# Moving the first block's gate projection into the second iteration, behind the second block's value products, with the third block loaded ahead of the gate weights

## Chip, cores and metric

The kernel runs on the 8 NeuronCores of one Trainium2 chip. Every core works on one prompt sequence of 2048 tokens and on 16 of the 128 sample rows, all with the same weights. The metric is the device time of the slowest core in microseconds; a profiled execution gives, for each core, the span from its first to its last instruction. Names used below: TensorE (PE in the profile, PEld for its weight loads), VectorE (DVE), ScalarE (ACT), GpSimd (POOL), SyncE (SP). A granted clock of 1.00 is TensorE's upper level of 2.4 GHz, 0.50 its lower one of 1.2 GHz.

## What is computed

One layer of a decoder trunk, and a final norm. The part that matters here is the first third, the mixer:

```
h = rmsnorm(x, norm_mix_g)
u, q, k, v, gate, f_low = split(h @ w_in)
pool_out = pool_mixer(u)                       # windowed means minus token, per-group linear map
log_f = log_sigmoid(f_low @ w_forget_up + b_forget) / 16
o, state = gla(q, k, v, log_f)                 # causal recurrence, 4 heads
o = rmsnorm(o, gla_norm_g) * silu(gate)        # the gate projection is h @ w_in[gate columns]
x = x + concat(pool_out, o) @ w_out
```

After it come cross attention over 256 memory tokens (whose keys and values for the prompt are computed from a normalised memory) and an MLP of 4096 hidden channels with squared ReLU. The samples pass through the same layer with a state and a cache of their own.

## The kernel before

Everything is held feature-major: 128 partitions, 8 chunks of the 1024 features, tokens along the free axis. The mixer works on 8 blocks of 256 tokens. The five engines each have a program of their own, written out by hand; an engine runs its instructions strictly in that order and waits on semaphores, which `S.inc(name, key)` and `S.at(name, key)` tie together. PSUM has a ring of six banks for most tiles, and `take` waits until the tile that had the bank six takes earlier has been read.

The names of the pieces, with block b: `n(b)` sums of squares for the norm (after ScalarE's squares `sqr_x(b)`; `root_x(b)` makes rstd; VectorE's `h(b)` writes the normalised block into hT, of which there are two), `fl(b)` and `z(b)` the low-rank forget gate (ScalarE's `gate_exp` and VectorE's `scan` and ScalarE's `decays` follow), `qk`, `u`, `v`, `g` the projections, `kt` the transposes of the keys, `sc`, `st`, `o` the recurrence, `ep` the sums for the head norm, `fold` a product that puts the pooling map into the output weights wout (once, in iteration 0), `wo` the output projection, `mem_norm` and `mem_proj` the memory's norm and projections.

TensorE's loop (L591 to L660) runs an iteration b from -1 to 6: it works on the recurrence of block b and on the projections of block nx = b + 1, in the order sc(b), qk(nx), st(b), n(b+2), u(nx), o(b), v(nx,0), ep(b), v(nx,1), then in iteration 0 eight folds and mem_norm, then kt(nx), g(nx), wo(b) with fl(b+2) and z(b+2) in between. Iteration -1 has only qk(0), u(0), v(0), kt(0), g(0), fl(1), z(1). The other engines' loops have the same order.

What hangs on g(0), the gate projection of the first block:
- ScalarE's `g(b, j)` writes Silu of it into sg. Silu is in another table than exponential and logarithm, so the profile shows an ACT_TABLE_LOAD ahead of it and one behind it.
- GpSimd's `gain_gates(b)` multiplies sg by the gain; it waits for both Silu of block b. `gates(b)` multiplies rst2 (the head norm's reciprocal root, from ScalarE's `ep`) by sg. In the profile the first is the instruction of L1673 and the second that of L1668. In GpSimd's program the order from the start is: loads, `pooled_rows(0)`, `keep_u(0)`, the load of w_km, and then for each b: `gain_gates(b)`, `pooled_rows(b+1, (0, 1))`, `gates(b)`, `pooled_rows(b+1, (2, 3))`, `keep_u(b+1)`.
- VectorE's `mixed(b, c)` multiplies the recurrence's output by rst2 and waits for `gates(b)`; in iteration 0 its copies of the folded wout come right behind, and TensorE's seventh fold needs the bank of the first, which VectorE reads. VectorE's `h(b)` waits for g(b-2), because it overwrites the hT that g read; it stands ahead of `mixed`.
- ScalarE's copy of `u(b)` into uT waits for `keep_u(b-1)` (named u_kept), which saves the last 16 columns of the block before.

Loads at the start: SyncE loads the blocks of x in turn, each after the one before has landed (x0, x1, x2, then the memory tokens memT, then x3). GpSimd issues the weights: wfl, wfu, wq; after x0 wk and idb; after x1 wu_, wv, wg, id16, sel4; after x2 wout. `wu__57`, `xT<-w_km` and `xT<-w_vm` in the rows are wu_, wkm and wvm.

Of the kernel before, what the change touches and what calls it, by code (L numbers as in the profile page):

```python
# [110 lines left out]
def write_program(counts, final):  # L111
# [47 lines left out]
    with ExitStack() as top:  # L159
        S = Signals(nc, top, counts, final)  # L160
# [189 lines left out]
        def pe_program(e):  # L350
            p = Engine(e)

            def take(key, of=ring):
                of.take(key)
                before = counts.before[key]
                if before is not None:
                    p.wait_ge(*S.free(before))
                return tile(key)
# [6 lines left out]
            def fm_pair(key, w, col, h):  # L365

                ps = take(key)
                for j in range(2):
                    i = mms(ps[:, j * BLK:(j + 1) * BLK], [w[:, k, col + j * 128:col + (j + 1) * 128] for k in range(8)], [h[:, k, :] for k in range(8)])
                i.then_inc(*S.inc("ps_full", key))  # L370
# [25 lines left out]
            def g(b, j):  # L396
                p.wait_ge(*S.at("w_g", 0))
                fm_pair(("g", b, j), wg, j * 256, hT[b % 2])
# [7 lines left out]
            def v(b, tt):  # L406
                ps = take(("v", b, tt))
                p.wait_ge(*S.at("w_v", 0))
                mms(ps[:, :], [hT[b % 2][:, k, tt * 128:(tt + 1) * 128] for k in range(8)], [wv[:, k, :] for k in range(8)]).then_inc(
                    *S.inc("ps_full", ("v", b, tt)))  # L410
# [180 lines left out]
            for b in range(-1, NBLK - 1):  # L591
                nx = b + 1
                i0, ni = PIECES.get(b, (0, 0))
                if b >= 0:
                    sc(b, 0)
                    sc(b, 1)
                qk(nx)
                if b >= 0:
                    st(b, 0)
                    st(b, 1)  # L600
                if 0 <= b < NBLK - 2:
                    n(b + 2)
                u(nx, 0)
                if b >= 0:
                    o(b, 0)
                u(nx, 1)
                if b >= 0:
                    o(b, 1)
                if ni:
                    s_outer(i0)  # L610
                v(nx, 0)
                if b >= 0:
                    ep(b, 0)
                    ep(b, 1)
                if ni:
                    s_outer(i0 + 1)
                v(nx, 1)
                if ni:
                    s_read(i0)
                if b == 0:  # L620
                    for gi in range(4):
                        fold(gi, 0)
                        fold(gi, 1)
                    mem_norm()
                kt(nx)
                if b == NBLK - 2:
                    take(("n2", 0))
                    sums(("n2", 0), sq2x, NB, range(4))
                if ni > 2:
                    s_outer(i0 + 2)  # L630
                if b == 3:
                    s_low()
                g(nx, 0)
                g(nx, 1)
                if b == 3:
                    s_proj()
                if ni:
                    s_read(i0 + 1)
                if b >= 0:
                    wo(b, 0)  # L640
                if b + 2 < NBLK:
                    fl(b + 2)
                if b >= 0:
                    wo(b, 1)
                if ni > 2:
                    s_read(i0 + 2)
                if b >= 0:
                    wo(b, 2)
                if b + 2 < NBLK:
                    z(b + 2)  # L650
                if b >= 0:
                    wo(b, 3)
                if b == 0:
                    mem_proj("mk", wkm)
                if b == 1:
                    mem_proj("mv", wvm)
                if b == 2:
                    make_A()
                    s_norm()
# [78 lines left out]
            b = NBLK - 1  # L738
# [120 lines left out]
        def act_program(e):  # L859
            a = Engine(e)  # L860

            def take(key):
                a.wait_ge(*S.at("ps_full", key))
                return tile(key)
# [67 lines left out]
            def g(b, j):  # L932
                ps = take(("g", b, j))
                if b:
                    a.wait_ge(*S.at("rg", b - 1))
                act(sg[:, 2 * j:2 * j + 2, :], ps[:, :].rearrange("p (h t) -> p h t", h=2), AF.Silu).then_inc(*S.inc("ps_out_act", ("g", b, j)))
# [86 lines left out]
            for b in range(-1, NBLK - 1):  # L1023
                nx = b + 1
                i0, ni = PIECES.get(b, (0, 0))
                if 0 <= b < NBLK - 2:
                    sqr_x(b + 2)
                    root_x(b + 2)
                if b == NBLK - 2:
                    a.wait_ge(*S.at("ps_full", ("g", b, 1)))  # L1030
                    a.wait_ge(*S.at("ps_out_dve", ("wo", 1, 3)))
                    sqr2(("n2", 0), 0, (0, 1), sq2x)
                if b >= 0:
                    state_bf(b, 0)
                u(nx, 0)
                if b >= 0:
                    osquare(b, 0)
                u(nx, 1)
                if b >= 0:
                    state_bf(b, 1)  # L1040
                    osquare(b, 1)
                if b == NBLK - 2:
                    a.wait_ge(*S.at("ps_out_dve", ("k", nx)))
                    sqr2(("n2", 0), 0, (2, 3), sq2x)
                v(nx, 0)
                if ni:
                    s_cast(i0)
                if b >= 0:
                    ep(b, 0)
                    ep(b, 1)  # L1050
                v(nx, 1)
                if ni:
                    s_cast(i0 + 1)
                    s_read(i0)
                if b == NBLK - 2:
                    root2(0)
                if b == 0:
                    a.wait_ge(*S.at("memT", 0))
                    sqr("m", memT[:], ("n", 2))
                    for gi in range(4):  # L1060
                        ps = take(("fold", gi, 1))
                        e.copy(out=wout[:, gi, 512:1024], in_=ps[:, :]).then_inc(*S.inc("ps_out_act", ("fold", gi, 1)))
                    ps = take("nm")
                    a.wait_ge(*S.at("hT", 2))
                    root("nm", ps[:, 0:256], rstd[:], 1024.0)
                if b == 3:
                    s_low()
                g(nx, 0)
                g(nx, 1)
                if b == 3:  # L1070
                    s_proj()
                if ni:
                    s_read(i0 + 1)
                if ni > 2:
                    s_cast(i0 + 2)
                if b + 2 < NBLK:
                    fl(b + 2)
                if ni > 2:
                    s_read(i0 + 2)
                if b + 2 < NBLK:  # L1080
                    gate_exp(b + 2)
                    decays(b + 2)
                if b == 0:
                    for i in range(4):
                        mem_out("mk", i)
                if b == 1:
                    for i in range(4):
                        mem_out("mv", i)
                if b == 2:
                    for i in range(4):  # L1090
                        a.wait_ge(*S.at(f"stg_out{i}", "mv"))
                        a.wait_ge(*S.at("mvT", i))
                    for i in range(1, 16, 2):
                        ps = take(("A", i))
                        e.copy(out=A[:, i // 2, 512:1024], in_=ps[:, :]).then_inc(*S.inc("ps_out_act", ("A", i)))
                    a.wait_ge(*S.at("xs", 0))
                    act(sqs[:], xT[:, :, T:TT], AF.Square).then_inc(*S.inc("sq", "s"))
                    ps = take("sn")
                    root("sn", ps[:, 0:NS], rstds[:], 1024.0)
# [42 lines left out]
            b = NBLK - 1  # L1142
# [480 lines left out]
        def pool_program(e):  # L1623
            g_ = Engine(e)

            def load(dst, src, name, key=0):
                e.dma_start(out=dst, in_=src).then_inc(*S.dma(name, key))  # L1627
# [63 lines left out]
            g_.wait_ge(*S.at("x1", 0))  # L1691
            load(wu_[:], wi_u, "w_u")
            load(wv[:], wi_v, "w_v")
            load(wg[:], wi_g, "w_g")
            load(id16[:], c_ident[0:16, 0:16], "w_id16")
            load(sel4[:], c_sel4, "w_sel4")
            g_.wait_ge(*S.at("x2", 0))
            load(wout[:], w_out, "w_out")
            pooled_rows(0, range(4))
            keep_u(0)  # L1700
# [1 line left out]
            for b in range(NBLK - 1):  # L1702
                nx = b + 1
# [158 lines left out]
```

## Time and profile before

| | |
|---|---|
| median of 3 runs | 987.38 us (985.06 to 987.54) |
| profiled execution | 983.59 us |
| its span, slowest core (7) | 982.1 us |
| spans of the 8 cores | 975.5 to 982.1 us |
| busy, TensorE | 906.5 us (92%) |
| busy, VectorE / ScalarE / GpSimd | 429.2 / 455.2 / 174.8 us |
| DMA | 85.75 MB, mean 87 GB/s |

The page of the profile gives busy times, the span in 40 slices, the DMA queues, the chain of work that ended last, and the costliest groups of instructions. A timeline row is: start in us from the span's start, duration in us, engine, line of the kernel, operation, output and inputs by the program's names, shape, how many instructions were merged (x8), and in square brackets how long the engine had been idle before and what ended that. A weight load (PEld) overlaps a matmul. The line is often that of a helper: L362 is the loop of matmuls that nearly all pieces of TensorE use, L867 ScalarE's activation, L1285 VectorE's scalar_tensor_tensor, so tiles name the piece better than lines.

### The profile page before, as it was taken

To read this page: it belongs to the slowest core of one execution; us is meant where nothing else is said; L and a number is where in the kernel's file an instruction comes from. 1 tells how busy PE (TensorE), PEld (TensorE's weight loads), DVE (VectorE), ACT (ScalarE), POOL (GpSimd) and SP (SyncE) were. 2 spreads that over 40 slices of the span, in tenths; PEclk is the share of its full clock that TensorE was granted. 3 is DMA by queue.
4 is the path that set the end of the run, shared out by engine and by line. 5 is a ranking of instruction groups with operands and counts; after the bars stand their busy time and mean duration, and the time that the engine had idled before them with its cause. 6 is when DMAs were issued, how large, how long until landed. Compare 5 with 4: busy or idle time off the path is not lost.

```text
span 982.1 us, 17016 instructions; the slowest of 8 cores (975.5 to 982.1 us)
## 1 busy us (share of the span) xinstructions
PE 906.5 (92%) x5911; PEld 530.8 (54%) x5911; DVE 429.2 (44%) x980; ACT 455.2 (46%) x805; POOL 174.8 (18%) x231
## 2 busy tenths in 40 slices
PE   2778998989896999999999999999999999999995
PEld 1557786767574543333334556555566556555563
DVE  2245565575766259575684222222221222223345
ACT  3254555535463556666557333333335334335542
POOL 2274535545654000000010000000000000000000
PEclk9888999998797999999999999999999999999998
DMA  8996451402115576566769502350052300001112
GB/s 189 191 175 114 126 108 24 151 1 66 55 35 88 90 161 181 132 153 169 194 126 160 102 1 36 52 86 1 1 86 39 48 1 1 1 1 76 76 77 119
DMA packets 27891, 85.75 MB, mean 87 GB/s; under 512 B 4224, under 2 KB 12704, under 8 KB 22816
## 3 DMA queue, kind: packets, MB, share of 16 engines
q0 software_dynamic: 9280, 42.03, 26.8%
q1 hardware_dynamic: 18528, 42.63, 13.0%
q8 instruction: 50, 0.82, 0.3%
q14 instruction: 33, 0.27, 0.1%
HBM read 113.34 MB, written 13.34 MB: 129 GB/s over the span
## 4 chain that ended last, share of the span: by engine, by line
PE 84%; DVE 5%; DMA 4%; ACT 3%; issue 3%; POOL 1%; DVEq 0%; ACTq 0%; POOLq 0%; SPq 0%
PE ps L362 78%; DMA xT<-xp 2%; DMA wv<-wi_v 2%; PE ps L583 2%; ACT sq L867 1%; PE ps L703 1%; DVE hT L1285 1%; POOL rst L1668 1%; ACT ez L867 1%; PE ps L830 1%; ACT rst L867 1%; DVE hm L1285 1%; DVE S L1285 1%; PE ps L723 0%; ACT L867 0%
## 5 line engine op out<-in xcount | busy, mean ns | idle before, releaser
L362 PE MATMUL ps<-a,wdn 128*128 128x452 bf16 (+1 forms) x1280 | 227.6, 337 | 0.0
L362 PE MATMUL ps<-hfT,wup 128*128 128x452 bf16 (+1 forms) x1280 | 227.4, 338 | 0.1
L1608 DVE TENSOR_TENSOR xT<-ps,xT 128x452 f32<-128x452 f32 (+1 forms) x160 | 93.9, 587 | 297.2 <-PE ps L362 297.1
L362 PEld LDWEIGHTS ps<-a,wdn 128*128 128x128 bf16 x1280 | 124.1, 97 | 100.3
L362 PEld LDWEIGHTS ps<-hfT,wup 128*128 128x128 bf16 x1280 | 124.9, 98 | 98.7 <-issue 0.6
L867 ACT ACTIVATE rr<-ps 128x452 f32<-128x452 f32 (+1 forms) x160 | 82.2, 514 | 204.2 <-PE ps L362 203.9
L867 ACT ACTIVATE a<-rr 128x452 bf16<-128x452 f32 (+1 forms) x160 | 87.8, 549 | 15.0 <-ACT rr L867 0.4
L362 PE MATMUL ps<-hm,A 128*128 128x512 bf16 x256 | 60.4, 391 | 7.7 <-DVE hm L1285 7.7
L362 PE MATMUL ps<-ex,B 128*128 128x512 bf16 x256 | 60.8, 380 | 0.6 <-DVE ex L1497 0.6
L1285 DVE SCALAR_TENSOR_TENSOR junk<-Kt,qb 128x256 bf16<-128x256 f32 x128 | 45.5, 420 | 11.2 <-DMA Kt<-ck 6.2
L867 ACT ACTIVATE sq<-xT 128x1024 bf16<-128x1024 f32 (+1 forms) x38 | 45.1, 1224 | 4.5 <-DMA xT<-xp 4.4
L362 PEld LDWEIGHTS ps<-hm,A 128*128 128x128 bf16 x256 | 24.4, 100 | 41.5 <-issue 16.2
L867 ACT ACT_TABLE_LOAD x17 | 21.8, 1283 | 45.1 <-PE ps L389 15.3
L362 PE MATMUL ps<-pl,wout 128*128 128x256 bf16 x256 | 39.0, 275 | 2.7 <-DVE mixO L1359 2.7
L1365 DVE TENSOR_TENSOR xT<-ps,xT 128x512 f32<-128x512 f32 x32 | 21.9, 685 | 44.4 <-PE ps L362 44.4
L362 PE MATMUL ps<-wv,hT 128*128 128x512 bf16 x128 | 36.3, 437 | 5.3 <-DMA wv<-wi_v 3.2
L1285 DVE SCALAR_TENSOR_TENSOR hT<-xT,gn,rstd 128x256 bf16<-128x256 f32 x64 | 36.0, 632 | 10.6 <-ACT rstd L867 10.6
L362 PEld LDWEIGHTS ps<-ex,B 128*128 128x128 bf16 x256 | 22.7, 98 | 30.8 <-issue 7.2
L1504 DVE TENSOR_TENSOR xT<-ps,xT 128x512 f32<-128x512 f32 x32 | 21.9, 687 | 39.1 <-PE ps L362 39.0
L362 PE MATMUL ps<-mixO,wout 128*128 128x256 bf16 x256 | 38.8, 275 | 0.0
L1627 POOL DMA_DIRECT2D wup<-w_up x8 | 4.2, 529 | 185.0 <-PE ps L362 175.9
L1627 POOL DMA_DIRECT2D Vb<-cv x16 | 8.5, 533 | 157.2 <-PE ps L362 157.2
(212 smaller groups left out, 1157.2 us busy)
## 6 DMA issues: line engine op xcount, KB each, us to landing
Kt<-ck SPq DMA_DIRECT2D x16, 1024.0 KB, 6.9
xT<-xp SPq DMA_DIRECT2D x8, 1024.0 KB, 8.3
Vb<-cv POOLq DMA_DIRECT2D x16, 512.0 KB, 8.2
wup<-w_up POOLq DMA_DIRECT2D x8, 1024.0 KB, 13.2
wdn<-w_down POOLq DMA_DIRECT2D x8, 1024.0 KB, 17.1
y_p<-yH SPq DMA_DIRECT2D x8, 904.0 KB, 3.8
wout<-w_out POOLq DMA_DIRECT2D x1, 2048.0 KB, 19.9
xT<-w_km POOLq DMA_DIRECT2D x1, 2048.0 KB, 19.9
```

The lines of the kernel that those rows point to most:

```text
L362: i = e.matmul(out, lhsT=lhs[k], rhs=rhs[k], start=k == 0, stop=k == len(lhs) - 1)
L583: i = e.matmul(ps[:, 0:n_], lhsT=ones_bf[:], rhs=sqb[qq % len(sqb)][:, c, 0:n_], start=qq == 0 and c == 0, stop=qq == 3 and c == 1)
L703: e.matmul(ps[:, :], lhsT=id16[:, s:s + 1].broadcast_to([16, 128]), rhs=qs_bf[:, half * 512:(half + 1) * 512], start=True, stop=True).then ...
L830: i = e.matmul(ps[:, 0:n_], lhsT=ones_bf[:], rhs=sq4[b][:, c, 0:n_], start=c == 0, stop=c == 7)
L867: return e.activation(out=out, in_=in_, func=func, **kw)
L1285: return e.scalar_tensor_tensor(out=out, in0=in0, scalar=scalar, in1=in1, op0=op0, op1=op1, **kw)
L1365: e.tensor_tensor(out=xv, in0=ps[:, :].rearrange("p (c t) -> p c t", c=2), in1=xv, op=ALU.add).then_inc(*S.inc("ps_out_dve", ("wo", b, j)))
L1504: e.tensor_tensor(out=xv, in0=ps[:, :], in1=xv, op=ALU.add).then_inc(*S.inc("ps_out_dve", ("out", b, ct)))
L1608: e.tensor_tensor(out=xv, in0=ps[:, 0:n_], in1=xv, op=ALU.add).then_inc(*S.inc("ps_out_dve", ("dn", p_, b, ct)))
L1627: e.dma_start(out=dst, in_=src).then_inc(*S.dma(name, key))
L1668: e.tensor_tensor(out=rst2[:], in0=rst2[:], in1=sg[:], op=ALU.mult).then_inc(*S.inc("rg", b))
```

## The change

Three programs get a new order; nothing is computed differently. The gate projection of block 0 is not issued in iteration -1 but in iteration 0, after v(1, 1) on TensorE and after the copy of v(1, 1) on ScalarE (there ahead of the squares of the memory tokens and the copies of the folds). VectorE's and GpSimd's loops stay as they are. On GpSimd's queue the wait for x2 moves up, ahead of the issues of wg, id16 and sel4, so that these three come after the third block has landed, still ahead of wout.

```diff
@@ TensorE, loop over b
                 v(nx, 1)
+                if b == 0:
+                    g(0, 0)
+                    g(0, 1)
                 if ni:
                     s_read(i0)
...
                 if b == 3:
                     s_low()
-                g(nx, 0)
-                g(nx, 1)
+                if b >= 0:
+                    g(nx, 0)
+                    g(nx, 1)
@@ ScalarE, loop over b
                 if b == 0:
+                    g(0, 0)
+                    g(0, 1)
                     a.wait_ge(*S.at("memT", 0))
                     sqr("m", memT[:], ("n", 2))
...
-                g(nx, 0)
-                g(nx, 1)
+                if b >= 0:
+                    g(nx, 0)
+                    g(nx, 1)
@@ GpSimd, loads
             load(wu_[:], wi_u, "w_u")
             load(wv[:], wi_v, "w_v")
+            g_.wait_ge(*S.at("x2", 0))
             load(wg[:], wi_g, "w_g")
             load(id16[:], c_ident[0:16, 0:16], "w_id16")
             load(sel4[:], c_sel4, "w_sel4")
-            g_.wait_ge(*S.at("x2", 0))
             load(wout[:], w_out, "w_out")
```

## Rows read from the trace of the kernel before

**Rows 1.** Spans and granted clock of the cores: core 0 and the slowest.

```profile
...
core 0: 980.4 us, clock 0.977
...
core 7: 982.1 us, clock 0.969
...
```

**Rows 2.** The page, chain that ended last, shares of the span by line.

```profile
...
PE ps L362 78%; DMA xT<-xp 2%; DMA wv<-wi_v 2%; PE ps L583 2%; ACT sq L867 1%; PE ps L703 1%; DVE hT L1285 1%; POOL rst L1668 1%; ACT ez L867 1%; PE ps L830 1%; ACT rst L867 1%; DVE hm L1285 1%; DVE S L1285 1%; PE ps L723 0%; ACT L867 0%
...
```

**Rows 3.** Timeline of core 7, 0 to 60 us: start, duration, engine, what, [idle before].

```profile
...
21.08 0.55 POOL L1627 DMA_DIRECT2D wg<-wi_g  x1
...
45.11 3.66 PE L362 MATMUL ps<-hT,wg 128*128 128x256 bf16 x32
...
47.10 1.28 ACT L867 ACT_TABLE_LOAD   x1 [1.37 <-PE ps L362]
...
48.39 1.09 ACT L867 ACTIVATE sg<-ps 128x512 f32<-128x512 f32 x2
...
48.69 1.04 PE L362 MATMUL ps<-hT,wfl 128*16 128x256 bf16 x8
...
50.84 1.28 ACT L867 ACT_TABLE_LOAD   x1 [0.66 <-PE ps L389]
...
52.14 0.60 ACT L867 ACTIVATE ez<-ps 128x512 f32<-128x512 f32 x1
...
```

**Rows 4.** Timeline of core 7, TensorE, 54 to 84 us.

```profile
...
58.98 1.87 PE L362 MATMUL ps<-sq,ones_bf 128*128 128x256 bf16 x8 [3.80 <-ACT sq L867]
60.65 3.62 PE L362 MATMUL ps<-hT,wu__57 128*128 128x256 bf16 x16
...
68.58 0.60 PE L456 MATMUL ps<-osq,ones_bf 128*128 128x256 bf16 x4
...
70.75 1.24 PE L464 MATMUL ps<-wout,wpT 128*128 128x512 bf16 x5
...
76.55 1.01 PE L464 MATMUL ps<-wout,wpT 128*128 128x512 bf16 x2 [3.69 <-DVE wout L1459]
...
```

**Rows 5.** Timeline of core 7, GpSimd, 56 to 100 us.

```profile
...
58.62 0.24 POOL L1663 COPY uT<-uT 128x64 f32<-128x64 f32 x1
...
60.13 1.90 POOL L1673 TENSOR_TENSOR sg<-sg,glag 128x1024 f32<-128x1024 f32 x1
65.20 0.95 POOL L1649 TENSOR_TENSOR tA<-uT 128x271 f32<-128x271 f32 x1 [3.18 <-ACT uT L924]
...
68.19 0.64 POOL L1649 TENSOR_TENSOR tA<-uT 128x271 f32<-128x271 f32 x1
...
70.76 0.72 POOL L1659 TENSOR_TENSOR pl<-tB,tA 128x256 bf16<-128x256 f32 x1
72.06 2.35 POOL L1668 TENSOR_TENSOR rst<-rst,sg 128x1024 f32<-128x1024 f32 x1 [0.58 <-ACT rst L867]
...
```

**Rows 6.** Timeline of core 7, ScalarE, 56 to 100 us.

```profile
...
64.41 0.59 ACT L924 COPY uT<-ps 128x512 f32<-128x512 f32 x1 [2.22 <-PE ps L362]
...
67.46 0.60 ACT L867 ACTIVATE osq<-ps 128x512 bf16<-128x512 f32 x1
...
71.76 0.57 ACT L930 CAST vbf<-ps 128x512 bf16<-128x512 f32 x1
...
```

**Rows 7.** Timeline of core 7, VectorE, 56 to 100 us.

```profile
...
63.60 3.79 DVE L1285 SCALAR_TENSOR_TENSOR hT<-xT,gn,rstd 128x256 bf16<-128x256 f32 x8
74.51 1.29 DVE L1359 TENSOR_TENSOR mixO<-ps,rst 128x512 bf16<-128x512 f32 x2 [7.12 <-POOL rst L1668]
...
```

**Rows 8.** Stretches of core 7, TensorE: busy time, granted clock, DMA share, GB/s.

```profile
...
76.50:81.00 4.50, 4.45 (x22) 0.50 0.13 25
...
```

**Rows 9.** Timeline of core 0, TensorE, 40 to 84 us.

```profile
...
48.63 3.65 PE L362 MATMUL ps<-hT,wg 128*128 128x256 bf16 x32 [1.72 <-DMA wg<-wi_g]
...
79.25 1.01 PE L464 MATMUL ps<-wout,wpT 128*128 128x512 bf16 x2 [4.18 <-DVE wout L1459]
...
```

**Rows 10.** Timeline of core 0, GpSimd, 30 to 75 us.

```profile
...
64.94 0.24 POOL L1663 COPY uT<-uT 128x64 f32<-128x64 f32 x1
...
```

## Prediction

> **What bounds the kernel now.** I read the spans of all cores first, then the chain that ended last, then the timelines of the stretch from 0 to 100 us, engine by engine, because the change touches nothing after it. The spans of the cores lie within 7 us of each other, and core 7 is the slowest with 982.1 us [rows 1]. The chain by line says TensorE for 78%, and only two transfers, the load of x and that of wv, with 2% each [rows 2]. Those two are the first loads, so after about 40 us no transfer sets anything: what delays TensorE after that delays the end. The question is only by how much the first block's gate projection, g(0), moves TensorE's later work.
>
> In the timeline TensorE stops twice near the change. The first stop ends at 58.98 us, after 3.80 us, on ScalarE's squares of block 2. The second ends at 76.55 us, after 3.69 us, on VectorE's copy of a folded wout tile [rows 4]. Each stop costs more than its length: the 16 matmuls of u(1,0) behind the first take 3.62 us, half rate, and in the 4.5 us behind the second the granted clock is 0.50, that is 1.2 instead of 2.4 GHz [rows 4, 8].
>
> What leads to the second stop? VectorE's product mixO(0) waits 7.12 us for GpSimd's product rst (call it gates(0)) and starts at 74.51 [rows 7]. GpSimd began it at 72.06, 0.58 us after its previous instruction, which ended at 71.48 [rows 5]. So ScalarE's rst and GpSimd's own queue set gates(0) almost together. That queue is, in order: gain_gates(0) (60.13, 1.90 us), the pooling of the first two groups of block 1 (65.20 to 71.48), gates(0) [rows 5]. gain_gates(0) needs ScalarE's Silu of g(0). Now it has it long before.
>
> **Part 1: g(0) leaves the first iteration.** TensorE starts g(0) at 45.11 and fl(1), the next piece, at 48.69 [rows 3]. With g(0) gone fl(1) starts at 45.11, 3.58 us earlier. ScalarE loads a table before the Silu (47.10, 1.28 us) and another after z(1) (50.84, 1.28 us) before the exponential at 52.14 [rows 3]. With no Silu between, that second load is gone from this chain: 1.28 us more. The chain z(1), scan, decays, squares is otherwise the same, so n(2) starts at 58.98 - 3.58 - 1.28 = 54.1 us, 4.9 us earlier. The count of loads stays the same: one now stands ahead of the Silu in iteration 0, one ahead of the memory norm's logarithm, which lies beside TensorE's g(1).
>
> **Part 2: three issues of GpSimd move behind its wait for x2.** wg, id16 and sel4 are issued at 21 to 22.6 us, in time in which GpSimd waits anyway; the first takes 0.55 us [rows 3], so about 1.63 us for the three. They now come after the wait, ahead of wout and of the pooling of block 0, and push keep_u(0), which ended at 58.86 [rows 5]. ScalarE's copy of u(1,0) waits for it. Against it stands that x2 lands earlier without wg beside it; I estimate 0.6 us on core 7 and 1.4 us on core 0, where wg was already needed while x2 was on its way (TensorE waited 1.72 us for it [rows 9]); between nothing and the whole 1.63. So keep_u(0) ends at 58.86 + 1.63 - 0.6 = 59.9 on core 7 and at 65.18 + 1.63 - 1.4 = 65.4 on core 0 [rows 10].
> - On core 7, if the clock falls again, u(1,0) ends 4.9 us before it did, its copy at 64.41 [rows 6] would be at 59.5, and keep_u holds it to 59.9; the pieces behind it still run 4.9 us earlier: v(1,1), which ended at 70.75 [rows 4], ends at 65.85.
> - On core 0 keep_u decides. From the copy of u(1,0) to the end of the second squares ScalarE has five instructions; two of the kind take 1.09 us together, 0.60 the last [rows 3, 6], so starts are 0.5 us apart and five take 2.6 us, and I take 2.4, since the cast of the state has half the columns. With 0.1 us more to TensorE, and 2.17 us from ep(0) to the end of v(1,1) [rows 4], that is 65.4 + 2.5 + 2.2 = 70.1 us.
>
> **Part 3: g(0) comes back behind v(1,1).** It takes what it took, 3.5 us, and what stands in line behind it is the point. VectorE's h(2) waits for it too (it overwrites g(0)'s input), and mixO(0) is queued behind h(2), whose 3.79 us [rows 7] end well before what follows. From the end of v(1,1):
> - g(0) 3.50, to ScalarE 0.25, the second Silu 0.60. The first Silu and its table load fit beside g(0): ScalarE is free at 72.33 - 4.9 = 67.4 [rows 6], the load ends at 68.7, both Silu (1.09 us [rows 3]) would end at 69.8, g(0) itself gives 70.2.
> - gain_gates(0), handover 0.15, then 1.90. The pooling of block 1, which in GpSimd's queue stands behind it, cannot use the time it waits: handover 0.15, then 6.28 us as before [rows 5], less 0.33 because h(2), beside which its first addition took 0.95 instead of 0.64 us [rows 5, 7], now lies beside gain_gates: 5.95.
> - gates(0), handover 0.15, then 2.35; from its end to TensorE's fold 2.14 (74.41 to 76.55 [rows 4, 5]).
> - Sum 3.50 + 0.25 + 0.60 + 0.15 + 1.90 + 0.15 + 5.95 + 0.15 + 2.35 + 2.14 = 17.14 us.
>
> So the last folds start at 65.85 + 17.15 = 83.0 us on core 7 instead of 76.55, **6.45 us later**, and at 87.2 instead of 79.25 on core 0 [rows 9], 8.0 us later. The 3.69 us stop becomes one of about 12 us, with g(0) ahead of it rather than inside it. From there TensorE's order and all waits are as before, relative to this point, and the half-rate stretch behind the stop is there before and after, so it costs nothing new (0 to 1 us more after so long a stop). Core 7: 982.1 + 6.45 = 988.6; core 0: 980.4 + 8.0 = 988.4 [rows 1]. Both kinds of core come to the same span. The profiled execution took 983.59 us, 1.5 above its span, so it would take about 990.1; the median of the three runs is 3.8 us above it, and 987.38 + 6.5 = 993.9, rounded to 994.0.
>
> **Bounds.** If TensorE keeps its clock through the shortened first stop (its start, 58.98 - 3.80 = 55.18, moves by 3.58 to 51.6, its end to 54.1: 2.5 us), core 7's chain is held by keep_u: 59.9 + 2.5 + 2.2 + 17.15 = 81.8, +5.2 us; if it falls, +6.45. I take the fall; the nearest row is the 3.80 us stop. gain_gates beside h(2) could stretch like the addition did, by 0.95/0.64: +0.9 us. wg itself took from 21.08 to at most 45.11 to arrive [rows 3], with wu and wv ahead of it; issued at some 40 us as first of its queue it can at worst be there at 64.3 us, before it is needed at 65.85, and I take no cost; on core 0 the same worst case is 2 us late.
>
> Two rules of the Trainium skill bear on these terms. "ScalarE: Activation LUTs", section What ACT_TABLE_LOAD costs, gives 1283 ns for the load and 1380 ns of drain with it. Here the load takes 1.28 us and the Silu starts 0.01 us after its end [rows 3], so this trace shows no drain; by the rule the Silu on GpSimd's path would end about 1.1 us later and the time would be 995. "GPSIMD Engine Reference", section Key points, says that GpSimd shares its SBUF interfaces with VectorE, with contention for VectorE instructions that have two SBUF inputs. The addition of 0.95 us beside h(2) agrees [rows 5, 7]; by it the 0.9 us on gain_gates would be paid and the time would be 994.8.
>
> **Rivals.**
> - *The stop is filled* (faster). If gates(0) were not late, g(0) would lie in the 3.69 us stop and TensorE would not stop: 65.85 + 3.5 for g(0) + 1.3 for six folds = 70.65, 5.9 us earlier than 76.55, and the half-rate stretch behind, about 2.6 us of loss, would go too: 987.4 - 8.5 = 979 us. It holds only if gates(0) starts by about 67 us, that is if gain_gates(0) and the pooling don't stand between. They do, in the program's order, with 8 us. Chance 0.07.
> - *The delay is absorbed* (same). A later stage might wait for something that doesn't move. Only a transfer could, and the chain has none after the first 40 us [rows 2]. 986 to 989.5. Chance 0.08.
> - *More is lost*. wg late by 2 us, or g(0) itself at the lower clock (7.0 instead of 3.5 us), on top of the sum: 998 to 1001. The lower clock lasts some 5 us behind the first stop, to about 60 us now, before g(0) starts; a new stop ahead of ep(0) would be needed. Chance 0.09.
> - The forecast, 990 to 998: 0.76.
>
> **Numbers.** What a measurement of this kernel can tell from no change is about 0.3%, 3 us. Slower by more than that: forecast and more lost, 0.85; same 0.08; faster 0.07. Low end: the fastest of the three runs plus the smaller shift, 985.06 + 5.2 = 990.3, taken to 989.5 towards the absorbed case. High end: 987.54 + 8.0 + 0.9 + 1 = 997.4, taken as 998. That leaves out the rest of the absorbed case, the filled stop and the larger loss, about 2 in 10.
>
> **What the profile after would show.** fl(1) right behind the transposes of block 0 with no table load before the exponential (part 1); n(2) some 5 us earlier and a shorter stop; three DMA issues ahead of wout's and ScalarE's copy of u(1,0) waiting for GpSimd (part 2); gain_gates(0) starting at about 70 us on the slowest core, behind a wait for ScalarE's sg, and gates(0) at about 78 to 82; a stop of TensorE of about 12 us ahead of the last folds, mixO still waiting for rst (part 3). I am wrong if gates(0) starts before 70 us, if the folds begin earlier than 76 us on core 7, or if the last folds come 6 us later and the end doesn't.

## The result, and the profile after

The changed kernel takes 991.87 us in the median, the kernel before beside it 987.46 us: ratio 1.0053, 95% interval 1.0033 to 1.0073. It is slower by about 5.2 us. Run again later, more often and beside other runs of the kernel before, it gave 993.24 against 986.9 us, ratio 1.005 (1.0022 to 1.0078). Some executions are left out of these ratios, in which the cores of a die ran at a lower clock throughout; the medians, which hold them, are 4.4 us apart.

| | before | after |
|---|---|---|
| median | 987.46 us | 991.87 us |
| profiled execution | 983.59 us | 992.0 us |
| spans of the cores | 975.5 to 982.1 us | 985.4 to 990.5 us |

The spans of the two cores that the prediction worked out, in the profiled execution after:

```profile
...
core 0: 989.9 us, clock 0.970
...
core 7: 985.4 us, clock 0.973
...
```

Core 7 shows the first 90 us of the change best, because wv landed there at nearly the same time in both profiles (TensorE's first value product at 38.60 us before, 38.98 after). TensorE on core 7 after, the answer to [rows 3] and [rows 4]:

```profile
...
45.63 1.04 PE L362 MATMUL ps<-hT,wfl 128*16 128x256 bf16 x8
...
54.88 1.70 PE L362 MATMUL ps<-sq,ones_bf 128*128 128x256 bf16 x8 [2.75 <-ACT sq L871]
...
63.31 0.60 PE L456 MATMUL ps<-osq,ones_bf 128*128 128x256 bf16 x4
...
65.47 3.66 PE L362 MATMUL ps<-hT,wg 128*128 128x256 bf16 x32
68.96 1.46 PE L464 MATMUL ps<-wout,wpT 128*128 128x512 bf16 x6
82.78 1.01 PE L464 MATMUL ps<-wout,wpT 128*128 128x512 bf16 x2 [12.36 <-DVE wout L1466]
...
```

fl(1), the first row, is now right behind the transposes, n(2) starts at 54.88 instead of 58.98, ep(0) at 63.31 instead of 68.58, and v(1,1) ends 5.3 us earlier, at 65.47. There stands g(0). Behind it six folds, and then a stop of 12.36 us where 3.69 us were; the last two folds start at 82.78 instead of 76.55. GpSimd on core 7, the answer to [rows 5]:

```profile
...
39.55 0.53 POOL L1634 DMA_DIRECT2D wg<-wi_g  x1 [18.19 <-DMA xT<-xp]
...
59.43 0.24 POOL L1670 COPY uT<-uT 128x64 f32<-128x64 f32 x1
...
70.00 1.95 POOL L1680 TENSOR_TENSOR sg<-sg,glag 128x1024 f32<-128x1024 f32 x1 [9.09 <-ACT sg L871]
...
78.30 2.34 POOL L1675 TENSOR_TENSOR rst<-rst,sg 128x1024 f32<-128x1024 f32 x1 [0.27 <-POOL pl L1666]
...
```

gain_gates(0) waits 9.09 us for ScalarE's Silu, the pooling of block 1 comes behind it, and gates(0) starts at 78.30 instead of 72.06. ScalarE and VectorE, for [rows 6] and [rows 7]:

```profile
...
47.80 0.60 ACT L871 ACTIVATE ez<-ps 128x512 f32<-128x512 f32 x1 [0.67 <-PE ps L389]
...
59.75 0.59 ACT L928 COPY uT<-ps 128x512 f32<-128x512 f32 x1 [1.76 <-POOL uT L1670]
...
67.46 1.28 ACT L871 ACT_TABLE_LOAD   x1 [0.41 <-PE ps L362]
68.75 1.09 ACT L871 ACTIVATE sg<-ps 128x512 f32<-128x512 f32 x2
...
```

```profile
...
69.31 6.35 DVE L1292 SCALAR_TENSOR_TENSOR hT<-xT,gn,rstd 128x256 bf16<-128x256 f32 x8 [9.75 <-PE ps L362]
80.75 1.29 DVE L1366 TENSOR_TENSOR mixO<-ps,rst 128x512 bf16<-128x512 f32 x2 [5.08 <-POOL rst L1675]
...
```

The exponential at 47.80 has no table load ahead. The copy of u(1,0) at 59.75 is released by GpSimd's keep_u, which ended at 59.67. h(2), VectorE's first row, takes 6.35 us instead of 3.79, and mixO(0) still waits for gates(0).

On this core less comes through to the end than to the folds: they start 6.2 us later, its span is 3.3 us longer (985.4 against 982.1). TensorE's g(1), behind the folds, and the start of wo(0), first before, then after:

```profile
...
79.49 4.84 PE L362 MATMUL ps<-hT,wg 128*128 128x256 bf16 x32
84.17 0.60 PE L362 MATMUL ps<-pl,wout 128*128 128x256 bf16 x4
...
```

```profile
...
85.72 3.70 PE L362 MATMUL ps<-hT,wg 128*128 128x256 bf16 x32
89.26 0.60 PE L362 MATMUL ps<-pl,wout 128*128 128x256 bf16 x4
...
```

The lower clock behind the stop was over 1.1 us sooner, so wo(0) moved by only 5.1 us. Another 1.5 us lie in iterations 4 to 6: core 7 was the only slow core there before (101.6 us for the three), and took 100.1 after.

In the page, the chain by line now has the pooling in it (tA, tB, pl), which was not there in [rows 2]:

```profile
...
PE ps L362 76%; DMA xT<-xp 4%; PE ps L583 2%; DVE hT L1292 1%; ACT sq L871 1%; PE ps L707 1%; POOL rst L1675 1%; PE ps L834 1%; POOL tA L1656 1%; DVE hm L1292 1%; DVE S L1292 0%; POOL pl L1666 0%; PE ps L727 0%; ACT rst L871 0%; POOL tB L1656 0%
...
```

Core 0 is of the other kind. TensorE there:

```profile
...
55.00 1.03 PE L362 MATMUL ps<-sq,ones_bf 128*128 128x256 bf16 x8 [2.29 <-ACT sq L871]
...
65.65 1.01 PE L456 MATMUL ps<-osq,ones_bf 128*128 128x256 bf16 x4 [3.73 <-ACT osq L871]
66.46 3.62 PE L362 MATMUL ps<-wv,hT 128*128 128x512 bf16 x8
69.88 4.37 PE L362 MATMUL ps<-hT,wg 128*128 128x256 bf16 x32
...
87.91 1.01 PE L464 MATMUL ps<-wout,wpT 128*128 128x512 bf16 x2 [12.37 <-DVE wout L1466]
...
```

It kept its clock at n(2), stopped 3.73 us ahead of ep(0) for the squares behind keep_u, and then ran v(1,1) in 3.62 us and g(0) in 4.37, part of it at the lower clock (0.50 granted from 66 to 70 us). Before, no core stopped there; in this profile six of the eight do, for 0.71 to 3.73 us.

One profile of each is thin, as the cores get wv between 37 and 45 us in any execution. With the second profiles (e0_before_again and e0_after_again) the means over 8 cores and two profiles are:

| mean start, us | before | after | difference |
|---|---|---|---|
| first value product | 41.8 | 40.9 | -0.9 |
| ep(0) | 70.2 | 64.4 | -5.8 |
| last folds | 78.2 | 84.8 | +6.6 |
| wo(0) | 85.5 | 91.7 | +6.2 |
| span | 980.6 | 987.3 | +6.7 |

So in the mean what the folds lose, the end loses. Nothing later absorbs it or adds more than some tenths of a microsecond, while a single core can end 3 us off that, as core 7 does. Over the executions of the later comparison the mean span of a core is 980.8 us before and 986.4 after, 5.7 us apart, where the four profiles have 6.7.

### The profile page after: what moved, and what is told of

It reads as the page before. It is cut to its first block, busy times and chain, and to the rows that moved or that the text cites. A ratio compares the mean times of both kernels' runs of the same rounds, so it can differ in the third digit from the quotient of the medians.

```text
span 990.5 us, 17015 instructions; the slowest of 8 cores (985.4 to 990.5 us)
## 1 busy us (share of the span) xinstructions
PE 901.2 (91%) x5911; PEld 528.6 (53%) x5911; DVE 434.6 (44%) x980; ACT 454.6 (46%) x805; POOL 175.2 (18%) x231
## 4 chain that ended last, share of the span: by engine, by line
PE 82%; DVE 4%; DMA 4%; POOL 3%; issue 3%; ACT 3%; DVEq 0%; POOLq 0%; ACTq 0%; SPq 0%
PE ps L362 76%; DMA xT<-xp 4%; PE ps L583 2%; DVE hT L1292 1%; ACT sq L871 1%; PE ps L707 1%; POOL rst L1675 1%; PE ps L834 1%; POOL tA L1656 1%; DVE hm L1292 1%; DVE S L1292 0%; POOL pl L1666 0%; PE ps L727 0%; ACT rst L871 0%; POOL tB L1656 0%
## 5 line engine op out<-in xcount | busy, mean ns | idle before, releaser
L1292 DVE SCALAR_TENSOR_TENSOR hT<-xT,gn,rstd 128x256 bf16<-128x256 f32 x64 | 38.4, 670 | 25.4 <-PE ps L362 14.2
L1511 DVE TENSOR_TENSOR xT<-ps,xT 128x512 f32<-128x512 f32 x32 | 22.1, 689 | 41.3 <-PE ps L362 41.3
L362 PE MATMUL ps<-hT,wu__57 128*128 128x256 bf16 x256 | 33.0, 286 | 5.0 <-DMA wu__57<-wi_u 5.0
```

The costliest lines, as they stand in the source:

```text
L362: i = e.matmul(out, lhsT=lhs[k], rhs=rhs[k], start=k == 0, stop=k == len(lhs) - 1)
L1292: return e.scalar_tensor_tensor(out=out, in0=in0, scalar=scalar, in1=in1, op0=op0, op1=op1, **kw)
L1511: e.tensor_tensor(out=xv, in0=ps[:, :], in1=xv, op=ALU.add).then_inc(*S.inc("ps_out_dve", ("out", b, ct)))
```

## The experiments

Each edit is against the kernel named in its expectation. "Mean" is over the 8 cores of the profiled execution. Ratios are to the kernel before.

**e0_before_again.** No edit.

> The kernel before once more, unchanged, for a second profile: the profiled execution of before took 983.6 us, 3.8 less than the median. Theory: the last folds start 36 us after wv has landed on the late cores, as in the first profile, and what differs from execution to execution lies behind, in iterations 4 and 5, where some cores run the value products at the lower clock and some do not (34.8 or 37 us for an iteration). Rival: the load phase varies by as much.

987.64 us. The last folds start 36.7 us after the first value product in the mean (36.2 in the first profile). From the recurrence of iteration 4 to that of iteration 6 a core takes 70.1 to 70.2 or 74.3 to 74.4 us (core 3: 35.3 + 34.9, core 5: 37.1 + 37.2), and three cores are of the long kind here, where one was in the first profile. The theory held in part. The rival's variation, 38 to 45 us for wv, is there too, and the first stop is a third source: core 7 kept its clock behind it and had its last folds 34.0 us after the first value product. How the slow kind of iteration looks on core 7 of the first profile, TensorE:

```profile
...
213.33 1.90 PE L362 MATMUL ps<-wv,hT 128*128 128x512 bf16 x8
...
218.91 0.58 PE L551 MATMUL ps<-vs,kM 16*128 16x256 bf16 x2 [2.93 <-DVE S L1285]
220.37 3.57 PE L362 MATMUL ps<-wv,hT 128*128 128x512 bf16 x8 [0.88 <-DVE S L1285]
...
```

The 8 value matmuls that took 1.90 us at 213.33 take 3.57 us behind the two waits for the sample states, at a granted clock of 0.50.

**e0_after_again.** No edit.

> The changed kernel once more, unchanged, with more rounds. Theory: 4.5 to 5.5 us over the kernel before (ratio 1.0045 to 1.0055), with the last folds 44 us after wv landed in the mean of the cores, as in the first profile. If the true shift is the 7.8 us by which the folds moved in the means of the two first profiles, the ratio is 1.008.

Ratio 1.005 (1.0022 to 1.0078), last folds 43.6 us after the first value product in the mean (44.2 in the first profile). The ratio came as the first theory said. The larger shift of 0.8% is just outside the interval; its profile of the kernel before was of an execution 3.8 us under the median, that of the changed kernel of one at the median.

**e1_pool_order.** Is it GpSimd's order that makes the long stop?

```diff
-                gain_gates(b)
+                if b:
+                    gain_gates(b)
...
                 pooled_rows(nx, (0, 1))
+                if b == 0:
+                    gain_gates(b)
```

> The changed kernel with one reorder on GpSimd: for block 0 the pooling of block 1's first two groups comes ahead of gain_gates(0) instead of behind it. My theory: the 12.4 us stop of TensorE ahead of the last folds is the chain Silu, gain_gates(0), pooling of two groups, gates(0), one behind the other. With the pooling ahead, it runs while GpSimd waits for the Silu, and gates(0) starts 6.2 us earlier (about 72 us on a core where it started at 78.3): the stop is about 6 us and the time 991.9 - 6.2 = 985.7 us, at or a little under the kernel before. Rival A, the late g(0) itself (TensorE and the Silu) sets the stop: 991.9, no change. Rival B, a later stage absorbs or gives back shifts: clearly less than 6 us gained though gates(0) moved by 6.

990.3 us, ratio 1.003 (1.0014 to 1.0046): some 2 us gained, not 6, and the interval overlaps that of the changed kernel, so the time alone shows little. gates(0) moved as expected, from 80.8 to 73.7 us in the mean, but the last folds only from 85.3 to 81.3. Its slowest core shows what holds them, VectorE, GpSimd and TensorE:

```profile
...
71.60 8.27 DVE L1292 SCALAR_TENSOR_TENSOR hT<-xT,gn,rstd 128x256 bf16<-128x256 f32 x8 [13.96 <-PE ps L362]
...
72.27 1.96 POOL L1680 TENSOR_TENSOR sg<-sg,glag 128x1024 f32<-128x1024 f32 x1 [3.30 <-ACT sg L871]
...
74.37 2.34 POOL L1675 TENSOR_TENSOR rst<-rst,sg 128x1024 f32<-128x1024 f32 x1
...
79.90 1.29 DVE L1366 TENSOR_TENSOR mixO<-ps,rst 128x512 bf16<-128x512 f32 x2
...
81.94 1.01 PE L464 MATMUL ps<-wout,wpT 128*128 128x512 bf16 x2 [9.23 <-DVE wout L1466]
...
```

gates(0) begins at 74.37 and ends at 76.71, but mixO(0) starts at 79.90, when h(2) ends, which now takes 8.27 us. The folds start 7.57 us after gates(0) began, not 4.49. Rival B's number came, but not its reason, as what takes the gain back stands ahead of the folds and not in a later stage: the chain on GpSimd is what makes the stop of the changed kernel, and 3 us behind it a second chain waits. Two single instructions of h(2), in narrower windows of the same timeline:

```profile
...
72.40 2.12 DVE L1292 SCALAR_TENSOR_TENSOR hT<-xT,gn,rstd 128x256 bf16<-128x256 f32 x1
```

```profile
...
74.44 2.56 DVE L1292 SCALAR_TENSOR_TENSOR hT<-xT,gn,rstd 128x256 bf16<-128x256 f32 x1
```

One took 2.12 us, over the time of gain_gates(0) (72.27 to 74.23), the next 2.56 us, over that of gates(0) (74.37 to 76.71). Alone, the eight of h(0) in the kernel before need 3.25 us together:

```profile
...
15.26 3.25 DVE L1285 SCALAR_TENSOR_TENSOR hT<-xT,gn,rstd 128x256 bf16<-128x256 f32 x8 [10.58 <-ACT rstd L867]
...
```

The two long ones make up 3.7 of the 5.0 us that h(2) takes more; the rest lies beside GpSimd's pooling, which follows gates(0).

**e2_old_loads.** Is it the new order of the loads?

```diff
-            g_.wait_ge(*S.at("x2", 0))
             load(wg[:], wi_g, "w_g")
             load(id16[:], c_ident[0:16, 0:16], "w_id16")
             load(sel4[:], c_sel4, "w_sel4")
+            g_.wait_ge(*S.at("x2", 0))
```

> The changed kernel with the old order of loads: wg, id16 and sel4 are issued ahead of the wait for x2 again, g(0) stays in the second iteration. My theory: the three issues hold GpSimd 1.55 us behind x2, so keep_u(0), which ScalarE's copy of u(1,0) waits for, ends earlier by 1.55 less what x2 loses beside wg: between 0.5 later and 1.6 us earlier, 990.9 us. The chain Silu, gain_gates, pooling, gates is the same 17.3 us. Rival, the new order of loads is the main cost of the change: 988 or less.

992.65 us, ratio 1.0067 (1.0047 to 1.0088), the interval overlaps that of the changed kernel. keep_u(0) started 20.1 us after the first value product in the mean, 20.5 in the changed kernel. The three issues and the earlier x2 nearly cancel: against the issue of memT, which marks that x2 has landed, keep_u(0) ends 19.1 to 19.5 us later in the old order and 20.5 to 21.1 in the new, and x2 lands 1.0 us after the first value product in the mean in the old, 0.0 in the new. The order of the loads is not the cost, and the rival's 988 is out. Where within its 2 us the effect lies stays open.

**e3_loads_only.** The other half of the change alone: the reverse of that edit, on the kernel before.

> The kernel before with the new order of loads alone: wg, id16 and sel4 behind the wait for x2, g(0) still in the first iteration. In the changed kernel wg landed 11 to 15 us after its issue at 40 to 44 us, at 51 to 58 us. My theory: g(0), ready at 45 to 49, waits for it 5 to 9 us, and all behind it with it: 987.2 + 7 = 994 us, 991 to 997. So the new order of loads is only possible with the late g(0). Rival, x2 and wv land so much earlier without wg beside them that it costs less than 2 us: 989 or less.

996.63 us, ratio 1.008 (1.005 to 1.011), within the range expected. TensorE on core 0, its first g(0):

```profile
...
56.99 5.83 PE L362 MATMUL ps<-hT,wg 128*128 128x256 bf16 x32 [10.07 <-DMA wg<-wi_g]
...
```

It waits 10.07 us for wg, and its matmuls run at the lower clock to begin with. So with g(0) in the first iteration this order of the loads costs some 8 us; with it in the second wg landed at 48 to 58 us, g(0) started at 64 at the earliest, and nothing waited for wg.

**e5_before_folds_first.** The stop of the kernel before, without the change: VectorE's copies go ahead of the product that waits.

```diff
-                if b >= 0:
+                if b >= 1:
                     mixed(b, 0)
                     mixed(b, 1)
                 if b == 0:
                     (the four copies of the folds)
                 kt(nx)
                 if b == 0:
+                    mixed(b, 0)
+                    mixed(b, 1)
                     scale_rows("nm", ...)
```

> The kernel before with one reorder on VectorE: in the second iteration the copies of the folded wout and of kT come ahead of the product mixO(0), which waits for GpSimd's gates(0). My theory: TensorE's stop of 3.7 us before the last two folds goes, because the bank is freed; folds, memory norm, kt and g(1) run on at the upper clock and wo(0) starts at 79 instead of 84.2 us on core 7 (the memory norm waits for ScalarE's squares at 74.1): 987.4 - 5.0 = 982.4 us. Rival, TensorE only moves the wait to wo(0), which also needs mixO: 985 or more.

980.7 us, ratio 0.9948 (0.9928 to 0.9968), 1.7 us better than expected; the rival's 985 is out. Core 7, TensorE and VectorE:

```profile
...
72.06 0.59 PE L464 MATMUL ps<-wout,wpT 128*128 128x512 bf16 x2 [0.48 <-ACT vbf L930]
...
75.67 3.66 PE L362 MATMUL ps<-hT,wg 128*128 128x256 bf16 x32
...
76.28 1.28 DVE L1359 TENSOR_TENSOR mixO<-ps,rst 128x512 bf16<-128x512 f32 x2
...
79.16 0.60 PE L362 MATMUL ps<-pl,wout 128*128 128x256 bf16 x4
...
```

The folds' wait of 3.69 us is gone, g(1) runs in 3.66 us instead of 4.84, and mixO(0), issued at 76.28, is there before wo(0) at 79.16. The 3.7 us stop and the lower clock behind it cost the kernel before some 5 us, and no g(0) was needed to get them back.

**e6_both.** This reorder and that of e1, on the changed kernel.

> The changed kernel with both reorders: pooling ahead of gain_gates(0) on GpSimd, fold and kT copies ahead of mixO(0) on VectorE. My theory: g(0) fills TensorE's time while the head norm runs, the first iteration is 4.9 us shorter, the last folds wait for nothing on GpSimd, and wo(0) starts at about 77.4 us on a core of the kind of core 7 (before 84.2): 987.4 - 6.8 = 980.6 us. Rival, the earlier start is worth nothing once the stop is gone (keep_u holds it): the same as the kernel before with the VectorE reorder alone, 982.4.

986.37 us, ratio 1.000 (0.9989 to 1.0011). Neither number came, and the time is above the rival's too. The mean start of wo(0) was 87.2, not 77.4: the fold copies now stand behind h(2) at 8.28 us, and gates(0) no longer matters.

**e4_folds_first.** The same without the reorder on GpSimd.

> The changed kernel with the fold and kT copies ahead of mixO(0) on VectorE, GpSimd's order left alone. My theory: h(2), not gates(0), holds the fold copies then. Without gates(0) beside it h(2) takes 6.4 us, as in the changed kernel, not 8.3 as in e6_both; the last folds start about 9.5 us after the silu's matmuls end instead of 17, TensorE works through memory norm and g(1) while GpSimd pools, and mixO is there just before wo(0) wants it: 985 us (ratio 0.998), 983.5 to 987, as fast as e6_both or 1 us faster although gates(0) is 6 us later. Rival, gates(0) is what counts at wo(0): 988.5 or more.

985.64 us, ratio 0.9981 (0.9959 to 1.0002), as expected, and no slower than e6_both although gates(0) starts at 80.1 us in the mean instead of 73.7. Its slowest core, VectorE, TensorE, GpSimd:

```profile
...
70.47 6.35 DVE L1292 SCALAR_TENSOR_TENSOR hT<-xT,gn,rstd 128x256 bf16<-128x256 f32 x8 [9.78 <-PE ps L362]
...
76.86 2.48 DVE L1466 CAST wout<-ps 128x512 bf16<-128x512 f32 x4
...
77.70 1.01 PE L464 MATMUL ps<-wout,wpT 128*128 128x512 bf16 x2 [6.12 <-DVE wout L1466]
...
79.47 2.35 POOL L1677 TENSOR_TENSOR rst<-rst,sg 128x1024 f32<-128x1024 f32 x1 [0.27 <-POOL pl L1668]
...
```

h(2) takes 6.35 us with gain_gates(0) and the pooling beside it, but not gates(0), and the copies start right behind it, 2.6 us before gates(0) even begins.

**e9_pool_h_last.** e1 with h(2) moved behind the fold copies.

```diff
-                if b + 2 < NBLK:
+                if b + 2 < NBLK and b:
                     h(b + 2)
...
                     (mixed(0, 0), mixed(0, 1) and the four copies of the folds)
+                    h(b + 2)
                 kt(nx)
```

> The changed kernel with the pooling ahead of gain_gates(0), as in e1_pool_order, and VectorE's h(2) behind mixO(0) and the fold copies. My theory: e1 gained only some 2 to 3 us of the expected 6 because mixO(0) then waited for h(2) instead of for gates(0); the last folds started 7.56 us after gates(0) began, against 4.49 in the kernel before. With h(2) behind, they start 4.5 us after it, 3.1 us earlier than in e1; some of it may be lost again at the memory norm's root, which waits for h(2): 988 us (ratio 1.001), 986.5 to 989.5. Rival, h(2) was not the wait: 990.3 as in e1.

988.64 us, ratio 1.0007 (0.999 to 1.0024), within the range expected. Core 4:

```profile
...
72.63 2.34 POOL L1676 TENSOR_TENSOR rst<-rst,sg 128x1024 f32<-128x1024 f32 x1
...
77.11 1.01 PE L464 MATMUL ps<-wout,wpT 128*128 128x512 bf16 x2 [6.07 <-DVE wout L1466]
...
78.68 5.69 DVE L1292 SCALAR_TENSOR_TENSOR hT<-xT,gn,rstd 128x256 bf16<-128x256 f32 x8
...
84.44 1.28 ACT L871 ACT_TABLE_LOAD   x1 [5.64 <-DVE hT L1292]
...
```

From gates(0) to the folds 4.48 us, as in the kernel before, where e1 had 7.57. The last row is the loss that the expectation left room for: the memory norm's root waits for h(2).

**e8_all_h_last.** Both reorders, and h(2) behind mixO(0).

> The changed kernel with both reorders and, in addition, VectorE's h(2) behind mixO(0) instead of ahead of the fold copies. My theory after the first runs: h(2), which waits for g(0) and stands ahead of everything on VectorE, takes 8.3 us there instead of 3.3, beside GpSimd's gain_gates(0) and gates(0), and holds the fold copies. Out of the way, TensorE goes from v(1,1) through g(0), folds, memory norm and g(1) without a stop: wo(0) at about 79 us in the mean of the cores (87.2 with both reorders alone, 80.7 for the kernel before with the fold copies first): 979 us (ratio 0.992), 978 to 981. Rival, the wait for h(2) is small and it is the late g(0) on TensorE that costs: 985 or more, like both reorders alone. A second rival, h(2) late now delays the memory norm's root and fl(2): 982 to 984.

987.08 us, ratio 0.9999 (0.9985 to 1.0012). wo(0) started at 79.5 us in the mean, as expected, and the time did not follow. From wo(0) to the memory projection it took 13.1 us in the mean instead of 8.5. Core 7, VectorE, ScalarE, TensorE:

```profile
...
80.76 5.45 DVE L1292 SCALAR_TENSOR_TENSOR hT<-xT,gn,rstd 128x256 bf16<-128x256 f32 x8
...
86.28 1.28 ACT L871 ACT_TABLE_LOAD   x1 [7.62 <-DVE hT L1292]
...
86.35 1.03 PE L362 MATMUL ps<-hT,wfl 128*16 128x256 bf16 x8 [2.28 <-DVE hT L1292]
...
```

ScalarE's root of the memory norm waits 7.62 us for h(2), and fl(2) on TensorE 2.28 us. The second rival had the place, but at 982 to 984 us it had too small a price. The first rival's 985 or more came for a reason that was not its own, since TensorE ran from g(0) through the folds with hardly a stop.

**e10_nm_own_buffer.** e8 with ScalarE's wait for h(2) taken away and that of fl(2) shortened.

```diff
                     ps = take("nm")
-                    a.wait_ge(*S.at("hT", 2))
-                    root("nm", ps[:, 0:256], rstd[:], 1024.0)
+                    root("nm", ps[:, 0:256], stg[3][:, 0, :], 1024.0)
...
                     (VectorE: the four copies of the folds)
+                    h(b + 2, range(3))
                 kt(nx)
                 if b == 0:
                     mixed(b, 0)
                     mixed(b, 1)
-                    h(b + 2)
-                    scale_rows("nm", 1, memT, mnT, rstd[:], "mnT", 0)
+                    h(b + 2, range(3, 8))
+                    scale_rows("nm", 1, memT, mnT, stg[3][:, 0, :], "mnT", 0)
```

> e8_all_h_last with the memory norm's root in a buffer of its own, so that it doesn't wait for h(2), and the first three of h(2)'s eight instructions ahead of the kT copy. In e8 wo(0) started at 79.5 us in the mean, 1.2 earlier than in e5_before_folds_first, but from there to the memory projection it took 13.1 us instead of 8.5, because ScalarE's root of the memory norm and fl(2) waited for h(2). My theory: with these two waits gone, the late g(0) costs nothing and the 1.2 us remain: 979.5 us (ratio 0.993), 978 to 981.5. Rival, the loss sits elsewhere behind g(0): 984 or more.

982.17 us, ratio 0.9947 (0.9919 to 0.9976). It beats both kernels, by as much as e5 does, though 2.7 us short of the 979.5 expected. wo(0) starts at 78.2 us in the mean, 2.5 earlier than in e5, but from there to the memory projection it still takes 11.1 us, 2.6 more than e5's 8.5, so the two come out equal. On core 7 two waits make up most of that:

```profile
...
82.81 1.03 PE L362 MATMUL ps<-hT,wfl 128*16 128x256 bf16 x8 [1.55 <-DVE hT L1291]
...
90.42 1.80 PE L362 MATMUL ps<-mnT,xT 128*128 128x256 bf16 x15 [0.81 <-DVE xT L1372]
```

The late g(0) is no gain in itself as far as these runs go; it costs nothing only once four other orders are changed with it.

## Why the prediction was right, and where it was not

The forecast was 994.0 us, the range 989.5 to 998.0, and slower by more than 0.3% with 0.85. Measured: 991.87, slower by 0.53%. The shift was given as 6.5 us and came as 5.2 (3.3 to 7.2), within its interval.

- **Part 1**, g(0) and a table load out of the first iteration: n(2) at 54.1 was forecast for core 7, 54.88 measured with wv 0.4 us later. Right to 0.4 us.
- **Part 2**, the three issues: right on core 7 (keep_u to end at 59.9, measured 59.67). On core 0 the term for x2 was mis-sized. The three issues themselves cost what I gave them: from memT's issue to the end of keep_u went 18.9 to 19.2 us before and 20.5 to 21.1 after, 1.6 us more. I took 1.4 us for what x2 gains without wg beside it. Before, SyncE's issue behind x2 stood 2.8 us after TensorE's first value product (46.14 and 43.30), after it 0.1 us (42.52 and 42.44): 2.7 us. (That core had the most; over the cores of both profiles the mean is 1.3 us, from 1.4 to 0.0.) keep_u ended 20.6 us behind that product instead of the 22.1 I had.
- **Part 3**, from the end of v(1,1) to the last folds 17.14 us: measured 17.31 on core 7 (65.47 to 82.78). Each piece is in the profile: gain_gates(0) at 70.00, gates(0) at 78.30, the stop 12.36 us. One small reading was wrong: I took 0.33 us off the pooling, as h(2) would lie beside gain_gates(0) alone, but h(2) reached into it, its first addition took 0.81 us, and the pooling 6.12 where I had 5.95. e1 confirms the chain: with the pooling out of it gates(0) starts 7 us earlier in the mean.
- **The clock.** The bound "falls or keeps" went both ways: core 7's first stop of 2.75 us cost it its clock for part of n(2) and u(1,0), core 0's of 2.29 did not (n(2) in 1.03 us). What I gave to the rival *more is lost*, a new stop ahead of ep(0), happened on core 0: 3.73 us, with v(1,1) in 3.62 instead of 1.89 us behind it. My own line for core 0, by which keep_u decides when ep(0) starts, has TensorE waiting there; I gave its clock behind that wait no price. It had one: the 2.2 us from ep(0) to the end of v(1,1) became 4.2, the 17.15 behind it 18.0. That took back what x2 had given and more, and core 0's folds started 45.5 us after the first value product where I had 43.9.
- **After the folds** the shift goes through in the mean: 6.6 us at the folds and 6.7 at the end. The rival *absorbed* is out. But core 7, on which the sum was built, did what I had written would prove me wrong: its folds came 6.2 us later and its end 3.3. I had 988.6 us for it and 988.4 for core 0, and 985.4 and 989.9 came; that one error is downwards and the other upwards, so that the shift is only 1.3 us off, is in part luck. One term behind the folds was off: I took the half-rate stretch behind the stop as unchanged or up to 1 us longer, and it was 1.1 us shorter on core 7 and 0.4 in the mean up to wo(0). The time of the slowest core, which moves with how many cores run their value products slowly in iterations 4 and 5, shows a little less of it.
- **The rival *the stop is filled***: the chain that spoke against it was shown, but its condition was incomplete. I wrote that it holds if gates(0) starts by about 67 us. No run reached that (73.7 in the mean in e1), but e1 brought gates(0) 7 us forward and the folds only 4, since h(2), which I had set aside because its 3.79 us "end well before what follows", then became the wait. That sentence was true of the changed kernel only.
- **The rule on contention** was weighed the wrong way round. I stretched gain_gates(0) by 0.9 us beside h(2). It took 1.95 us instead of 1.90, and VectorE paid: 6.35 us for h(2) instead of 3.3, of which one instruction on core 7, beside gain_gates(0) (70.00 to 71.95), has 1.6 us and the five behind it, beside the pooling, the rest:

```profile
...
70.11 2.12 DVE L1292 SCALAR_TENSOR_TENSOR hT<-xT,gn,rstd 128x256 bf16<-128x256 f32 x1
```

"SBUF — State Buffer" in the Trainium skill, section Who interferes with whom, says that a VectorE instruction with two SBUF inputs contends with a GpSimd instruction that reads SBUF, that the ports they share are an exclusive lock, and that the order of issue decides who blocks. The trace agrees: the GpSimd instruction had begun 0.11 us earlier, and the one of h(2) ended only after it.

- **The rule on the table load**, the 1.38 us of drain that "ScalarE: Activation LUTs" in the Trainium skill gives in section What ACT_TABLE_LOAD costs: the trace does not agree. ScalarE's load at 67.46 takes 1.28 us and the Silu starts at 68.75; another load on the core starts 0.02 us behind the activation ahead of it (87.84 behind 87.82) and the next one 0.01 us behind the load.

## What to carry to other kernels

Before a piece is moved into a stop, list what waits for its result on every engine and what is queued behind those waits: here GpSimd's gain_gates(0) stood ahead of 6 us of pooling and VectorE's h(2) ahead of mixO(0) and the fold copies, and a hole of 3.7 us became one of 12.4. Ask first whether the wait that makes the hole is needed there at all; VectorE's copies, put ahead of the product that waited, gave 5 us with no piece moved. And after each cure read the next wait: four of them stood behind one another here, and each looked harmless until the one ahead was gone.

## What the runs showed that I had not expected

- A product on GpSimd can stop VectorE for its whole length. h(0), eight instructions of 128x256, takes 3.3 us alone. h(2) takes 3.8 to 5.3 us on the cores of the kernel before, with only pooling beside it, 6.35 with gain_gates(0) (1.95 us) and pooling, and 8.27 with gates(0) (2.34 us) as well.
- A stop of 2.75 us was followed by the lower clock on core 7, one of 2.29 us on core 0 was not, in the same execution. The length alone did not decide it: in the second profile of the changed kernel it was the other way round, on cores 1 and 5.

```profile
...
54.45 1.81 PE L362 MATMUL ps<-sq,ones_bf 128*128 128x256 bf16 x8 [2.31 <-ACT sq L871]
...
```

```profile
...
53.75 1.03 PE L362 MATMUL ps<-sq,ones_bf 128*128 128x256 bf16 x8 [2.76 <-ACT sq L871]
...
```

  From n(2) to the end of v(1,0) a core takes 6.9 us where the clock stayed and 8.6 or more where it fell; core 5 and core 1 here are examples. In iterations 4 and 5, where TensorE waits 2.9 and 0.9 us, the same program takes 68.2 to 74.4 us; iteration 6 gives about 1 us of the difference back.
- With wg, id16 and sel4 out of x2's way, x2 landed 2.7 us earlier on core 0, as seen against the first value product, and 1.3 us in the mean over both profiles, though those loads stood last in their own queue.
